# A hybrid encoder layer on eight cores: first norms between chunks, Fourier units in the rotary stage, reciprocals on a thin tile, output tiles interleaved

**Trace summary.** The page is one execution under the profiler, slowest core; times in us unless marked ns, Lnnn a source line. Parts: engine busy times, 40 slices in busy tenths (PEclk is TensorE's granted clock), DMA queues, the critical chain, the costliest instruction groups (busy, mean ns, idle before and its releaser), DMA issues.

```text
span 2895.6 us, 37811 instructions; the slowest of 8 cores (2884.1 to 2895.6 us)
## 1 busy us (share of the span) xinstructions
PE 2698.7 (93%) x12797; PEld 1154.8 (40%) x13048; DVE 1386.6 (48%) x1922; ACT 954.3 (33%) x1247; POOL 181.7 (6%) x229
## 2 busy tenths in 40 slices
PE   4999999898999899999979999998889998999997
PEld 2444444432322344444434444444233233444443
DVE  2443434645445743333574343457354467343436
ACT  2211112577777111111341111136778760111113
POOL 1000000220000100000010000003100010000001
PEclk9999999999999999999979999998999999999999
DMA  9112223211120142113470221141020105022202
GB/s 223 17 31 36 44 44 95 74 25 20 39 88 1 30 94 37 21 31 60 111 209 2 44 44 18 27 124 52 17 59 30 59 1 88 1 44 44 44 1 117
DMA packets 31416, 155.44 MB, mean 54 GB/s; under 512 B 4224, under 2 KB 4608, under 8 KB 22272
## 3 DMA queue, kind: packets, MB, share of 16 engines
q0 software_dynamic: 11504, 77.21, 15.9%
q1 hardware_dynamic: 19728, 75.80, 7.3%
HBM read 200.84 MB, written 29.36 MB: 79 GB/s over the span
## 4 chain that ended last, share of the span: by engine, by line
PE 86%; DVE 5%; issue 4%; ACT 2%; DMA 2%; POOL 0%; DVEq 0%; SPq 0%; ACTq 0%; POOLq 0%
PE pp L927 20%; PE pp L931 20%; PE pp L950 20%; PE pp L810 8%; PE pp L797 5%; PE pp L888 3%; PE pp L964 2%; PE pp L823 2%; PE pp L785 1%; DVE hbuf L1186 1%; DMA xs<-x 1%; ACT arena L1068 1%; PE pp L854 1%; PE pp L922 1%; PE pp L865 1%
## 5 line engine op out<-in xcount | busy, mean ns | idle before, releaser
L1032 ACT ACTIVATE arena<-pp 128x512 f32<-128x512 f32 x352 | 210.2, 597 | 1526.4 <-PE pp L927 1481.7
L950 PE MATMUL pp<-arena 128*128 128x512 bf16 x2758 | 649.9, 382 | 27.3 <-DVE xs L1224 21.5
L1210 DVE TENSOR_TENSOR arena<-pp,arena 128x512 bf16<-128x512 f32 x336 | 232.4, 692 | 908.0 <-PE pp L931 905.6
L927 PE MATMUL pp<-hm,arena 128*128 128x512 bf16 x2627 | 640.8, 385 | 10.3 <-DVE hm L1159 6.3
L931 PE MATMUL pp<-hm,arena 128*128 128x512 bf16 x2635 | 634.0, 381 | 2.8
L1068 ACT ACTIVATE arena<-pp 128x1024 bf16<-128x1024 f32 x512 | 519.9, 1024 | 164.7 <-PE pp L797 99.6
L1224 DVE SCALAR_TENSOR_TENSOR xs<-pp,xs 128x512 f32<-128x512 f32 x768 | 503.8, 688 | 114.7 <-PE pp L950 64.0
L950 PEld LDWEIGHTS pp<-arena 128*128 128x128 bf16 (+1 forms) x2816 | 272.9, 98 | 390.7 <-issue 89.2
L927 PEld LDWEIGHTS pp<-hm,arena 128*128 128x128 bf16 x2688 | 264.1, 99 | 329.9 <-issue 26.9
L931 PEld LDWEIGHTS pp<-hm,arena 128*128 128x128 bf16 x2688 | 264.2, 98 | 321.5 <-issue 10.6
L810 PE MATMUL pp<-arena 128*128 128x512 bf16 x972 | 293.3, 390 | 10.0 <-issue 6.7
(11 more groups left out here) (90 smaller groups left out, 1212.7 us busy)
## 6 DMA issues: line engine op xcount, KB each, us to landing
arena<-ffn_groups POOLq DMA_DIRECT2D x60, 1024.0 KB, 16.8
xs<-x SPq DMA_DIRECT2D x32, 512.0 KB, 11.7
y<-xs SPq DMA_DIRECT2D x32, 512.0 KB, 2.8
park<-xs SPq DMA_DIRECT2D x24, 512.0 KB, 3.2
xs<-park SPq DMA_DIRECT2D x24, 512.0 KB, 8.2
xs<-csmat SPq DMA_DIRECT2D x4, 2048.0 KB, 15.4
xs<-rope SPq DMA_DIRECT2D x8, 512.0 KB, 3.8
xs<-w_out_rows POOLq DMA_DIRECT2D x2, 2048.0 KB, 20.2
```

The source lines that it names most:

```text
L927: ins = pe.matmul(bank(q), lhsT=wg[:, d, ci * 128:(ci + 1) * 128], rhs=rhs(d), start=(d == 0), stop=(d == 7))
L950: ins = pe.matmul(bank(b), lhsT=ab[lo:128, ci, cols], rhs=wd[lo:128, ci, dh * 512:(dh + 1) * 512], start=(ci == 0), stop=(ci == n_c - 1))
L1032: act.activation(out=out, in_=bank(k % 2 * 2, 64 if half else 128), func=AF.Silu).then_inc(*tick("silu", tag[1:]))
L1210: dve.tensor_tensor(out=actb[o % 2][:, ci, :], in0=bank(k % 2 * 2 + 1), in1=silub[k % 2], op=ALU.mult) \
```

**Old kernel.**

| quantity | before |
|---|---|
| median of the runs | 2894.2 us |
| profiled execution, own time | 2897.14 us |
| its span | 2895.6 us |
| PE busy | 2698.7 us (93%) |
| DVE busy | 1386.6 us (48%) |
| ACT busy | 954.3 us (33%) |
| granted TensorE clock, mean of the slowest core | 0.968 |
| chain that ended last | PE 86%, DVE 5%, issue 4%, ACT 2%, DMA 2% |

**Computes.**

```python
for _ in range(DEPTH):                       # DEPTH = 1; D_MODEL 1024, SEQ 2048, D_FF 2752
    x = x + 0.5 * swiglu(rms_norm(x, ffn1_norm), ffn1_w_gate, ffn1_w_up, ffn1_w_down)
    h = rms_norm(x, mix_norm)
    u = h @ w_in                             # 512 Fourier | 8x64 q | 2x64 k | 2x64 v
    f_out = fourier_mixer(u[..., :o0], fnet_w, fnet_b)      # real part of a 2-D DFT, then a map per group
    a_out = gqa_attention(u[..., o0:o1], u[..., o1:o2], u[..., o2:], q_norm, k_norm)  # norm, rotary, softmax
    x = x + jnp.concatenate([f_out, a_out], axis=-1) @ w_out
    x = x + 0.5 * swiglu(rms_norm(x, ffn2_norm), ffn2_w_gate, ffn2_w_up, ffn2_w_down)
return rms_norm(x, final_norm)
```

**Change tried.** Four edits. (1) In the first feed-forward pass the norm tiles of the next block stand between the chunks of a block; at the change of sequence, blocks of the second pass of one sequence and the first pass of the next alternate, for which the weight groups of the first sequence's second pass swap their two buffers. The first weight loads are issued behind the first x tiles. (2) Four Fourier units of block 0 are issued in the rotary stage and evacuated by ScalarE, two of block 3 after it. (3) The softmax sums go over a DRAM row to a 128x8 tile, are inverted there, and come back by broadcast DMAs on the SP queue; the steps between `acc`, `rcp` and `om` go from 5 to 11. (4) Turned tiles and norm tiles stand singly among the output projection and the `down` tiles.

```diff
-    def gate_up(self, s, which, gi, tb, extra=None):
+    def gate_up(self, s, which, gi, tb, extra=()):
+        parts = [(e, part) for e in extra for part in range(4)]
+        n = len(GROUPS[gi])
+        for ci in range(n):
             self.chunk[(s, which, gi, tb, ci)] = len(self.chunk)
             self.put("gu", s, which, gi, tb, ci)
-            if extra:
-                self.norm_tiles(*extra, ci)
+            for e, part in parts[len(parts) * ci // n:len(parts) * (ci + 1) // n]:
+                self.norm_tiles(*e, part)
...
-        out = U(0) + U(3) + U(1) + C((0, 1)) + U(2) + [("put", "cs", s, 1), ("put", "ldout", s)] + C((2, 3)) + [("Z",)]
+        out = U(3)[2:] + U(1) + C((0, 1)) + U(2) + [("put", "cs", s, 1), ("put", "ldout", s)] + C((2, 3)) + [("Z",)]
...
         for b in range(1, 4):
-            w = W(b)
+            w = []
             for k in range(4):
-                w.insert(2 + 4 * k, ("put", "h", s, 2, 4 * (b - 1) + k))
-            out += [("need", b)] + w + [("T", T) for T in range(4 * b - 4, 4 * b)]
+                T = 4 * b + k
+                w += [("W", T, 0), ("put", "h", s, 2, T - 4), ("W", T, 1), ("put", "sq", s, 2, T)]
+                if k:
+                    w.append(("T", T - 5))
+            out += [("need", b)] + w + [("put", "rs", s, 2, b), ("T", 4 * b - 1)]
...
-                    pending += [("rcp", s, i, 0), None, ("rcp", s, i, 1), None, ("om", s, i)]
+                    pending += [None, None, None, None, ("rcp", s, i), None, None, None, None, ("om", s, i), None]
...
-        prev = None
+        for part in range(4):
+            self.norm_tiles(0, 1, 0, part)
+        self.turn_block(0, 1, 0)
         for b in range(4):
-            for part in range(4):
-                self.norm_tiles(0, 1, b, part)
-            self.turn_block(0, 1, b)
             self.gate_up(0, 1, 0, b)
-            if prev:
-                self.down(0, 1, *prev)
-            self.gate_up(0, 1, 1, b)
+            if b:
+                self.down(0, 1, 1, b - 1)
+            self.gate_up(0, 1, 1, b, [(0, 1, b + 1)] if b < 3 else ())
+            if b < 3:
+                self.turn_block(0, 1, b + 1)
             self.down(0, 1, 0, b)
-            prev = (1, b)
...
-            self.down(s, 1, LAST, 3)
+            self.down(s, 1, LAST, 3, [[("h", s, "m", 8 + k)] for k in range(4)])
...
                 self.put("pj", s, b, c)
+                if j in (0, 1, 2, 3):
+                    self.unit(s, ("U", 0, j), 0)
                 if j:
                     self.put("mx", s, *order[j - 1])
-                if b == 0 and c < 4:
-                    self.norm_tiles(s, "m", 3, c)
-                if j == 5:
+                if j == 2:
+                    self.turn_block(s, "m", 2)
+                if j in (2, 3, 4, 5):
+                    self.norm_tiles(s, "m", 3, j - 2)
+                if j == 7:
                     self.turn_block(s, "m", 3)
                     self.put("cs", s, 0)
...
             self.put("mx", s, *order[-1])
+            self.unit(s, ("U", 3, 0), 0)
+            self.unit(s, ("U", 3, 1), 0)
...
-            for T in range(12, 16):
-                self.put("h", s, 2, T)
-            self.down(s, 2, 0, 0)
+            self.down(s, 2, 0, 0, [[("h", s, 2, T)] for T in range(12, 16)])
...
+            n = s + 1
+            self.put("ldshort", n, 1)
+            self.put("ld", n, 1, 1)
+            self.put("gain", n, 1)
+            self.put("xload", n, 0)
+            self.gate_up(s, 2, LAST, 1, [(n, 1, 0)])
+            self.down(s, 2, LAST, 0)
+            self.turn_block(n, 1, 0)
+            self.gate_up(s, 2, LAST, 2, [(s, "f", 0)])
+            self.put("xload", n, 1)
+            self.down(s, 2, LAST, 1)
+            self.gate_up(n, 1, 0, 0)
+            self.down(s, 2, LAST, 2)
+            self.gate_up(n, 1, 1, 0, [(s, "f", 1)])
+            self.put("xload", n, 2)
+            self.down(n, 1, 0, 0)
+            self.gate_up(s, 2, LAST, 3, [(n, 1, 1)])
+            self.down(n, 1, 1, 0)
+            self.turn_block(n, 1, 1)
+            self.gate_up(n, 1, 0, 1)
+            self.down(s, 2, LAST, 3)
+            self.put("ld", n, 1, 2)
+            self.gate_up(n, 1, 1, 1, [(s, "f", 2), (n, 1, 2)])
...
+        def offset(s, which, gi):
+            return 24 * ((gi + 1 + (s == 0 and which == 2)) % 2)
...
+                elif kind == "acc":                      # sync_program
+                    _, s, i = tag
+                    w.wait_ge(*after("acc", (s, i, 1)))
...
+                    sp.dma_start(out=den_d[0:1, 0:512], in_=osb[i % 2][64:65, :]).then_inc(*tick("sums", (s, i, 0), 16))
+                    sp.dma_start(out=den_d[0:1, 512:1024], in_=dsb[i % 2][0:1, :]).then_inc(*tick("sums", (s, i, 1), 16))
+                    w.wait_ge(*after("sums", (s, i, 1)))
...
+                    sp.dma_start(out=thin[:, 0, :], in_=den_d[0, :].rearrange("(p f) -> p f", p=128)).then_inc(*tick("thin", (s, i), 16))
+                elif kind == "rcp":
+                    _, s, i = tag
+                    w.wait_ge(*after("rcp", (s, i)))
...
+                    sp.dma_start(out=den_d[1, :].rearrange("(p f) -> p f", p=128), in_=thin[:, 1, :]).then_inc(*tick("inv", (s, i), 16))
+                    w.wait_ge(*after("inv", (s, i)))
+                    sp.dma_start(out=dsb[i % 2][0:64, :], in_=den_d[1:2, 0:512].partition_broadcast(64)) \
+                        .then_inc(*tick("wide", (s, i, 0), 16))
+                    sp.dma_start(out=osb[i % 2][64:128, :], in_=den_d[1:2, 512:1024].partition_broadcast(64)) \
+                        .then_inc(*tick("wide", (s, i), 16))
...
                 if kind == "setup":                      # pool_program
-                    short(0, 1)
                     pool.memset(mhalf[:], -0.5).then_inc(*tick("const", 0))
                     pool.memset(eps[:], EPS).then_inc(*tick("const", 1))
-                    w.wait_ge(*after("wgtS", (0, 1, 0, "up")))
+                    w.wait_ge(*after("xio%d" % (SLOTS[0][0] * 4 + 1), ("in", 0, 1)))
+                    short(0, 1)
+                    w.wait_ge(*after("xio%d" % (SLOTS[0][0] * 4 + 3), ("in", 0, 3)))
                     group(0, 1, 1)
...
-                    dve.tensor_copy(out=o[0:64, :], in_=bank(4)[0:64, :]).then_inc(*tick("acx", (s, i, 0)))
-                    dve.tensor_copy(out=d[0:64, :], in_=bank(4)[64:128, :]).then_inc(*tick("acc", (s, i, 0)))
-                    dve.tensor_copy(out=o[64:128, :], in_=bank(5)[64:128, :]).then_inc(*tick("acx", (s, i, 1)))
-                    dve.tensor_copy(out=d[64:128, :], in_=bank(5)[0:64, :]).then_inc(*tick("acc", (s, i, 1)))
+                    dve.tensor_copy(out=o, in_=bank(4)).then_inc(*tick("acc", (s, i, 0)))
+                    dve.tensor_copy(out=d, in_=bank(5)).then_inc(*tick("acc", (s, i, 1)))
                 elif kind == "rcp":
-                    _, s, i, half = tag
-                    d = dsb[i % 2][:, 256 * half:256 * half + 256]
-                    w.wait_ge(*after("acc", (s, i, 1)))
-                    dve.reciprocal(out=d, in_=d).then_inc(*tick("rcp", (s, i, half)))
+                    _, s, i = tag
+                    w.wait_ge(*after("thin", (s, i)))
...
+                    dve.reciprocal(out=thin[:, 1, :], in_=thin[:, 0, :]).then_inc(*tick("rcp", (s, i)))
```

More of the change, by code:

```diff
@@ L313, in build @@
             self.put("park", s, 0)
-            self.gate_up(s, 1, LAST, 2, (s, "m", 0))
+            self.gate_up(s, 1, LAST, 2, [(s, "m", 0)])
             self.down(s, 1, LAST, 1)
@@ L317, in build @@
             self.turn_block(s, "m", 0)
-            self.gate_up(s, 1, LAST, 3, (s, "m", 1))
+            self.gate_up(s, 1, LAST, 3, [(s, "m", 1)])
             self.down(s, 1, LAST, 2)
@@ L323, in build @@
                 self.norm_tiles(s, "m", 2, part)
-            self.down(s, 1, LAST, 3)
+            self.down(s, 1, LAST, 3, [[("h", s, "m", 8 + k)] for k in range(4)])
             self.put("gain", s, "f")
-            for part in range(2, 4):
-                self.norm_tiles(s, "m", 2, part)
             order = [(b, c) for b in range(4) for c in range(5)]
@@ L374, in build @@
             self.down(s, 2, *prev)
[L375 to L383, removed]
             if not more:
-                self.gate_up(s, 2, LAST, 2, (s, "f", 0))
+                self.gate_up(s, 2, LAST, 1)
+                self.down(s, 2, LAST, 0)
+                self.gate_up(s, 2, LAST, 2, [(s, "f", 0)])
                 self.down(s, 2, LAST, 1)
@@ L394, in build @@
                 continue
[L395 to L431, removed]
@@ new lines, in build @@
+            self.gate_up(n, 1, 1, 0, [(s, "f", 1)])
[8 more added lines that the diff above has]
+            self.gate_up(n, 1, 1, 1, [(s, "f", 2), (n, 1, 2)])
+            self.put("xload", n, 3)
+            self.down(n, 1, 0, 1)
@@ L432, in build @@
+            self.turn_block(n, 1, 2)
+            self.gate_up(n, 1, 0, 2)
+            self.down(n, 1, 1, 1)
```

(72 more changed lines are left out.)

16 lines of the change are left out of this document (8 added, 8 removed).

**Effect.** The edit saved 1.3% of the run time.

The changed kernel takes 2854.7 us (median of four runs, 2852.5 to 2859.0) against 2894.8 us of the kernel before, a ratio of 0.9866 with a 95% interval of 0.9851 to 0.988: 1.3% faster, by 40 us. The forecast was 2832. Executions in which the cores of one die ran at a visibly lower clock are left out of all ratios, and where an experiment had several of them, the times of its other executions are given and its trace is read on the other die.

A forecast was written before the change was run, and what follows sets the result against it. The prediction took TensorE, busy 93% of the span, as the bound, so only idle and lower-clock stretches could be won. Its terms 20 + 20 + 14 + 8 = 62 us, from 2894, gave 2832 us, range 2790 to 2872.

The forecast's parts named there:

- Reciprocals: Attention softmax sums: thin reciprocals free 110.5 us of half-idle VectorE, TensorE gets little; gain and loss put equal.
- The small transfers queue behind bulk loads: Softmax sums' two DMA hops: VectorE waits in order for them behind matrix and parked-row loads; loss put equal to gain.
- the way to 2952 us: Slower case: three bulk loads a sequence each hold small transfers, VectorE and fillers 20 us, 120 in all; slower by over 2%: 0.05.
- Change of sequence: From 1480 to 1520 us: 24.7 us lost by idle time and clock, of which norms between chunks win 20.
- Opening: First feed-forward blocks: norms between chunks remove most of 8.5 and 9.9 us lost, and some first-block dip: 20 us.
- Six Fourier units out of each sweep: Attention sweep: 48 fewer matmuls, 9.5 us a sequence, shorten the rest behind it; rotary holes take most; 14 us net in two.
- Norm tiles between output tiles: Output projection: moved norm tiles touch the 5.6 us L950 waited for VectorE; 4 us each, 8 together.

**Why the prediction was right in direction and too large.**

The measured change is -40 us (ratio 0.9866, 0.9851 to 0.988); the forecast was -62.

The main cause of the gain is that the attention sweeps became shorter, 37 us of the 46 by which the stages fell at the median core, and that needs two of the edits together: the softmax sums are inverted on a thin tile of 8 columns and not on a wide one of 512, and six units of the Fourier mixer (48 matmuls) leave each sweep. The runs make a square:

| | other edits absent | other edits present |
|---|---|---|
| wide reciprocals | 2894.8 us | 2899.1 and 2901.8 us |
| thin reciprocals | 0.9953 of before, 2881.7 to 2884.3 us | 2854.7 us |

The thin reciprocals alone gave 12 to 14 us, the other three edits without them nothing (rather 5 us more), all four 40. The sweeps say which of the other three counts (us, first and second sequence):

| | Fourier units in the sweep | Fourier units out of it |
|---|---|---|
| wide reciprocals | 338.6, 339.1 | 339.7, 339.8 |
| thin reciprocals | 331.9, 330.6 | 320.5, 320.1 |

Three of these have the other edits too; the first is the kernel before, and with the thin reciprocals alone added to it the sweeps took 334.5 and 329.9.

What the wide form costs was tested. Its 512 columns were inverted in two instructions of 256 columns, two steps of the list apart; with four of 128, three steps apart, the kernel took 2864.5 us and not 2899.1 to 2901.8, although VectorE's reciprocals rose from 109.4 to 115.0 us. In the trace with two it is the unbroken run on VectorE (four copies of a finished block and at least 1.75 us of reciprocal before the next evacuation) that stops TensorE: the fillers, the Fourier and projection matmuls put between the attention steps, have only two spare PSUM banks, and once both are full TensorE stood 2.8 us behind one reciprocal and 5.8 us behind two. Of the 46 us between the wide and the thin form, 36 are that.

Step by step:

- *Reciprocals: "VectorE is half idle; TensorE gets little; gain and loss equal" (0 us).* Wrong, and the largest miss: putting the wide form back cost 46 us. The step argued from VectorE's busy share over the span. What counted was how long one stretch of VectorE's list kept it from the next evacuation.
- *The small transfers queue behind bulk loads, and VectorE waits in order.* Right as a mechanism: VectorE stood 14.3 us for a transfer of 4 KB and TensorE 11.1 us. It occurred once a sequence, not at three bulk loads (the way to 2952 us), for 5.7 to 11.1 us of TensorE by core, and was worth 10 us each: with the small transfer issued ahead of the bulk loads, by moving the DFT matrix load to GpSimd's list, the sweeps fell from 320 to 310 us and the ratio to 0.9797 (0.9762 to 0.9832). A shared queue is not needed for the wait: the next hop took 16.2 us with both bulk loads on another queue and the 16 DMA engines full (share 1.02).
- *Change of sequence: 20 of 24.7 us won.* Wrong: 242.4 us before, 242.9 after. The losses were split and not removed: TensorE's idle time in the stage was 16.5 us before and 16.5 after (core 4). Two blocks carry two norms each in four chunks, and behind each of them TensorE stood 5.4 us. With one of these taken apart its hole fell to 1.4 us and the time did not change (0.9877, 0.9858 to 0.9897), as the idle time of the stage fell only from 16.5 to 14.7 us.
- *Opening: 20 us.* It gave 13.6 at the median, 7 to 21 by core. TensorE's waits between the blocks shrank to 2 us, but on some cores the clock fell nevertheless; see the last section. The slowest core decides the time, and it was one of these. On it (core 4) the 200th matmul of 512 columns ended at 89.0 us and not at 95.8, and the 500th at 178.0 and not at 185.3: nearly all of its 7 us come from the first block, with its earlier start, and not from the two gaps between blocks that the sum was read from. On core 2 the gaps gave 11.6 us more.
- *Six Fourier units out of each sweep: 14 us.* The size held: with them back in the sweep the kernel took 13 us more. The path was told wrongly. The sweep became shorter, by 11 us each, and not the rest behind it, which stayed at 43 to 46 us; the rotary stages took 11.3 us of these 21.9 back. The list explains it: in both versions 128 matmuls of the output projection stand in the sweep, as the blocks wait for the attention blocks that they need. And the gain came only with reciprocals that do not block VectorE: with the wide ones the sweep took 339.7 us without the units and 338.6 with them. TensorE's idle time took the place of the matmuls (27.5 against 17.8 us a sweep on core 4), in waits of 5.8, 4.3 and 3.5 us behind copies and reciprocals, where the kernel before has one of 4.8. Which moved unit brings them there was not isolated.
- *Norm tiles between output tiles: 8 us.* The entry to the second pass gained 13 us in the two sequences. The last weight group of the first pass, where norm tiles were also put between the `down` tiles, became 6.6 us longer in each, and with the Fourier units back in the sweep the rotary stage behind it was 4.6 and 5.3 us shorter than in the kernel before; so most of it looks like work moved over the stage's bound. This edit was not run by itself.

So that the sum came within 22 us is luck, as errors of both signs met: nothing for the reciprocals, without which nothing was gained, and 20 us for a change of sequence that gave none.

**What to carry to other kernels.**

Read an engine that empties PSUM banks by its longest stretch between two evacuations, against the number of spare banks, and not by its busy share: splitting the same work into pieces that stand apart was worth 36 us here. Where a compute engine waits in order for a small DMA, look up which bulk loads are issued within a few us ahead of it, and issue the small one first. Before a block is given norms to carry between its chunks, compare what one chunk leaves free on the norm engines with what is put there; two norms in four chunks only moved the hole.

**What the runs showed of the hardware that was not expected.**

In the opening two cores of one execution had the same waits and not the same clock. Core 0, then core 4 (order of time, PE alone):

```profile
93.70 0.61 PE L818 MATMUL pp<-mats_sb,hbuf 128*128 128x128 bf16 x8 [1.42 <-DVE hbuf L1235]
94.99 0.61 PE L818 MATMUL pp<-mats_sb,hbuf 128*128 128x128 bf16 x8 [0.68 <-DVE hbuf L1235]
95.65 4.76 PE L983 MATMUL pp<-arena 128*128 128x512 bf16 x15
100.34 1.90 PE L960 MATMUL pp<-hm,arena 128*128 128x512 bf16 x8
```

```profile
96.31 0.61 PE L818 MATMUL pp<-mats_sb,hbuf 128*128 128x128 bf16 x8 [1.42 <-DVE hbuf L1235]
97.51 0.80 PE L818 MATMUL pp<-mats_sb,hbuf 128*128 128x128 bf16 x8 [0.59 <-DVE hbuf L1235]
98.09 8.51 PE L983 MATMUL pp<-arena 128*128 128x512 bf16 x16
106.53 3.60 PE L960 MATMUL pp<-hm,arena 128*128 128x512 bf16 x8
```

After the same 2 us of waits core 0 kept 2.4 GHz and core 4 went to 1.2 GHz for a while: eight matmuls took 3.60 and not 1.90 us. The granted clock of the 20 us from 100 was 1.00 there and 0.71 here. Core 2, with waits of 1.42 and 0.59 us as on core 4, also stood at 1.00, and cores 1 and 5 at 0.74 and 0.81. In the kernel before, with 4 us of idle time at this place, all eight cores stood at 0.74. So the shortened gap gave back idle time on every core, but the clock only on some, and the slowest core is one of those whose clock fell as before.

On 128 partitions a reciprocal of 8 columns took 201 ns, one of 128 columns 928 ns and one of 256 columns 1733 ns, while the round trip of the sums through DRAM costs no busy time of a compute engine, but 1.6 us for the hop into the tile at the median and 16.8 under two loads of 2 MB.
